# Bias-table loads moved behind the gate projections, and bf16 weight stores issued per eighth of a unit

## The chip, the cores and the metric

The kernel runs on one Trainium2 chip as the same program on all 8 NeuronCores, each on its own eighth of the tokens, with no exchange between cores. The metric is device time in microseconds, of the slowest core. The profile is that of one execution on its slowest core (core 2).

## The reference

One layer of a hybrid decoder on x of shape (4, 8192, 1024), with 16 meta tokens put ahead of each sequence:

```python
u = rms_norm(h, norm_mix_g);  z = u @ w_in          # pool | q | k | v | gate_p | gate_a
pooled = multiscale_pool(z_pool)                    # causal means over 2/4/8/16, minus the token
mixed  = einsum("blgc,gcd->blgd", pooled, pool_w);  y_pool = (mixed * pool_scale) @ w_pool_br
s = q k^T / 8 + bias[t5_bucket(dist)]               # window 128, 16 q heads, 4 kv heads, meta keys, sinks
y_attn = softmax_with_sink(s) v @ w_attn_br
h = h + (sigmoid(z_gp) * y_pool + sigmoid(z_ga) * y_attn) @ w_out
h = h + square(relu(rms_norm(h, norm_mlp_g) @ w_up)) @ w_down
return rms_norm(h, norm_final_g)[:, 16:]
```

The softmax is computed without a running maximum: exp of the scores times exp of the bias. So the kernel needs exp of the two bias tables, `tab_cur` ([128, 4, 512] f32, 1 MB: keys of the query's own block) and `tab_mp` ([128, 8, 1024] f32, 4 MB: meta keys and the block before, in a variant for the first block and one for the others). They are first used in attention.

## The kernel before

**Tiles.** A core has 4096 tokens: eight tiles (`t`) of 512 tokens, four blocks of 128. A tile goes through RMS norm and transposes, the five input projections (pool, q, kv, two gates), pooling and its per-group product (`w_pw`), the pool branch (`w_pb`) beside attention over 16 (block, kv head) items, the attention branch (`w_ab`), the output projection (`w_out`), a second RMS norm, the up projection in four parts, the down projection in four parts, and the final norm. In the first tile only, a prologue of 128 + 16 rows (`x_pro`) goes through the norm and part of the projections too.

**Weights.** They come as 17 units (`UNITS`), 15 of them of 8192 columns (4 MB as f32, 2 MB as bf16), in the order in which the tile uses them, through a ring of three bf16 slots (`wring`, `issue_unit`, line 269). In the first tile, each unit is read as f32 in loads of 1024 columns (512 KB, rows of 4 KB) into four staging buffers (`stg`), cast from there to its slot in eight pieces by ScalarE and VectorE in turn (act, dve, act), and, once all eight are cast, written to a bf16 copy in memory (`wbf`) with one store (line 307). From the second tile on, a unit is one load of the bf16 copy (line 312).

**Order.** Everything is emitted in one program order (class `Prog`); a helper turns reads and writes of named buffers into semaphore waits. Each engine works through its own list in order, and all DMAs are issued by SP in its list's order, so an instruction that waits holds up all behind it on its engine. Casts stand in a list of their own (`WQ["ops"]`): `pump()` (line 260), called ahead of each group of matmuls, emits entries up to one cast, `need()` (line 315) issues units two ahead and emits what the unit at hand still lacks, and `emit_loads()` keeps the loads four ahead of the casts. Attention's products call no pump.

By this count, ahead of the pooling products of the first tile the first four casts of `w_pb` have been emitted and all eight of its loads; casts 4 to 7 of `w_pb` come with the first four pooling groups (pieces 4 and 7 on VectorE, 5 and 6 on ScalarE), the loads of `w_ab` when `w_pw` is asked for, its casts with the `w_pw` products, and those of `w_out` with the `w_pb` products, which stand between the first and the second attention item.

**Tables.** Lines 227 to 237 load `tab_cur` through staging buffers 2 and 3 and `tab_mp` through all four in turn, before the loads of `x_pro` (lines 410 and 411), of the first tile's `x_own` blocks (line 412) and of the first weights. Their exps (lines 229 and 235) are ScalarE's first instructions. The f32 buffer `tmpf` (three parts of 512 columns) is used first in attention (line 590).

Of the kernel before, what the change touches and what calls it, by code (L numbers as in the profile page):

```python
# [9 lines left out]
AF = mybir.ActivationFunctionType  # L10
# [13 lines left out]
NSTG = 4  # L24
# [111 lines left out]
def build_program(nt=NT, taps=None):  # L136
    taps = taps or set()
    nc = bass.Bass("TRN2", target_bir_lowering=False)
    P = Prog(nc)
# [4 lines left out]
    wbf = [nc.dram_tensor(n + "_bf", [128, sz], BF16).ap() for n, sz, _ in UNITS]  # L144
    scl_d = nc.dram_tensor("scl", [128, 24], F32, kind="ExternalInput").ap()
    gfin_d = nc.dram_tensor("gfin", [1, D], F32, kind="ExternalInput").ap()
    tabmp_d = nc.dram_tensor("tab_mp", [128, 8, 1024], F32, kind="ExternalInput").ap()
    tabcur_d = nc.dram_tensor("tab_cur", [128, 4, 512], F32, kind="ExternalInput").ap()
# [17 lines left out]
    tmpf = A("tmpf", [128, 3, TT], F32)  # L166
    PT = A("PT", [128, 3, 3 * TT], BF16)
    Emp = A("Emp", [128, 8, 1024], BF16)
    Ecur = A("Ecur", [128, 4, 512], BF16)
# [5 lines left out]
    wring = A("wring", [128, NSLOT, 8192], BF16)  # L175
    stg = A("stg", [128, NSTG, 1024], F32)
    stgf = stg[:].rearrange("p a b -> p (a b)")
# [33 lines left out]
    def tap(name, ap, reads):  # L211
        if name not in taps:
            return
        shp = list(ap.shape)
        t = nc.dram_tensor("tap_" + name, shp, ap.dtype, kind="ExternalOutput").ap()
        tap_outs[name] = t
        P.dma("sp", "tap_" + name, lambda e, t=t, ap=ap: e.dma_start(out=t, in_=ap), reads=reads)
# [6 lines left out]
          writes=["gfin"])  # L224
    P.dma("sp", "stg0", lambda e: e.dma_start(out=stgf[:, 0:1216], in_=cst_d), writes=[("stg", 0), ("stg", 1)])
    P.op("dve", lambda e: e.tensor_copy(out=cb[:], in_=stgf[:, 0:1216]), reads=[("stg", 0), ("stg", 1)], writes=["cb"])
    P.dma("sp", "stg2", lambda e: e.dma_start(out=stgf[:, 2048:4096], in_=tabcur_d.rearrange("p a b -> p (a b)")),
          writes=[("stg", 2), ("stg", 3)])
    P.op("act", lambda e: e.activation(out=Ecur[:].rearrange("p a b -> p (a b)"), in_=stgf[:, 2048:4096], func=AF.Exp),
         reads=[("stg", 2), ("stg", 3)], writes=["Ecur"])  # L230
    si = 0
    for j in range(8):
        P.dma("sp", f"stg{si}", lambda e, j=j, si=si: e.dma_start(out=stg[:, si, :], in_=tabmp_d[:, j, :]),
              writes=[("stg", si)])
        P.op("act", lambda e, j=j, si=si: e.activation(out=Emp[:, j, :], in_=stg[:, si, :], func=AF.Exp),
             reads=[("stg", si)], writes=[("Emp", j)])
        si = (si + 1) % NSTG

    W = {"issued": 0}
    cast_rr = [0]  # L240
    WQ = {"loads": [], "ops": [], "li": 0, "ci": 0, "groups_done": 0, "ngroups": 0}

    def wslot_keys(slot):
        return [("ws", slot, p) for p in range(8)]
# [24 lines left out]
    def issue_unit(n):  # L269
        t, u = divmod(n, NU)  # L270
        name, sz, srow = UNITS[u]
        slot = n % NSLOT
        if t == 0:
            pc = sz // 8
            per_load = max(1, 1024 // pc)
            p = 0
            while p < 8:
                npc = min(per_load, 8 - p)
                s = WQ["ngroups"] % NSTG
                WQ["ngroups"] += 1  # L280
                WQ["loads"].append(lambda s=s, u=u, p=p, npc=npc, pc=pc: P.dma(
                    "sp", f"stg{s}",
                    lambda e: e.dma_start(out=stg[:, s, 0:npc * pc], in_=wsrc[u][:, p * pc:(p + npc) * pc]),
                    writes=[("stg", s)]))
                for q in range(npc):
                    piece = p + q
                    src = stg[:, s, q * pc:(q + 1) * pc]
                    dst = wring[:, slot, piece * pc:(piece + 1) * pc]
                    eng = ("act", "dve", "act")[cast_rr[0] % 3]
                    cast_rr[0] += 1  # L290
                    if srow is None:
                        if eng == "act":
                            fn = lambda e, src=src, dst=dst: e.activation(out=dst, in_=src, func=AF.Copy)  # L293
                        else:
                            fn = lambda e, src=src, dst=dst: e.tensor_copy(out=dst, in_=src)
                    else:
                        sc = scl[:, srow * 8 + piece: srow * 8 + piece + 1]
                        if eng == "act":
                            fn = lambda e, src=src, dst=dst, sc=sc: e.activation(out=dst, in_=src, func=AF.Copy, scale=sc)  # L299
                        else:  # L300
                            fn = lambda e, src=src, dst=dst, sc=sc: e.tensor_scalar(out=dst, in0=src, scalar1=sc,
                                                                                    scalar2=None, op0=ALU.mult)
                    WQ["ops"].append((n, lambda eng=eng, fn=fn, s=s, slot=slot, piece=piece: P.op(
                        eng, fn, reads=[("stg", s), "scl"], writes=[("ws", slot, piece)]), q == npc - 1, "cast"))
                p += npc
            if nt > 1:
                WQ["ops"].append((n, lambda u=u, slot=slot, sz=sz: P.dma(
                    "sp", f"wst{u}", lambda e: e.dma_start(out=wbf[u], in_=wring[:, slot, 0:sz]),
                    reads=wslot_keys(slot), writes=[("wbf", u)]), False, "store"))
            emit_loads()  # L310
        else:
            P.dma("sp", f"wld{slot}", lambda e, u=u, slot=slot, sz=sz: e.dma_start(out=wring[:, slot, 0:sz], in_=wbf[u]),
                  reads=[("wbf", u)], writes=wslot_keys(slot))

    def need(t, u):
        n = t * NU + u
# [97 lines left out]
    for t in range(nt):  # L414
# [17 lines left out]
        for (B, src, col) in blocks:  # L432
            rd = ["uTp"] if src is uTp else [("uTb", t % 2, B - B0)]
            for half in range(2):
# [4 lines left out]
                    out=zp[:, zslot(B), half * 512:(half + 1) * 512], in_=bank(bk)),  # L439
                    reads=BK(bk), writes=[("zp", zslot(B), half)])  # L440
        w, wk = need(t, 1)
        w = w.rearrange("p (k c) -> p k c", k=8)
        for c in range(8):
            bk = nextbank()
            mm_group(bk, 8, lambda kc, w=w, c=c: w[:, kc, c * 128:(c + 1) * 128], lambda kc, uTc=uTc: uTc[:, kc, :],
                     reads=uT_r + wk)
            P.op("act", lambda e, bk=bk, c=c: e.activation(out=arena[:, c, :], in_=bank(bk), func=AF.Copy, scale=0.125),
                 reads=BK(bk), writes=[("ar", c)])
        w, wk = need(t, 2)
        w = w.rearrange("p (k c) -> p k c", k=8)  # L450
        if first:
            for p in range(2):
                bk = nextbank()
                mm_group(bk, 8, lambda kc, w=w, p=p: w[:, kc, p * 128:(p + 1) * 128], lambda kc: uTp[:, kc, :],
                         reads=["uTp"] + wk, out=bank(bk)[:, 0:128 + NMETA])
                P.op("dve", lambda e, bk=bk, p=p: e.tensor_copy(out=Kr[:, kslot(0), p, :], in_=bank(bk)[:, 0:128]),
                     reads=BK(bk), writes=[("K", kslot(0), p)])
                P.op("dve", lambda e, bk=bk, p=p: e.tensor_copy(out=KTm[:, p, 0:NMETA], in_=bank(bk)[:, 128:128 + NMETA]),
                     reads=BK(bk) + ["KTm"], writes=[("KTm", p)])
            bk = nextbank()  # L460
            mm_group(bk, 8, lambda kc: uTp[:, kc, 0:128], lambda kc, w=w: w[:, kc, 256:512], reads=["uTp"] + wk,
                     out=bank(bk)[:, 0:256])
            P.op("dve", lambda e, bk=bk: e.tensor_copy(out=Vr[:, kslot(0), :], in_=bank(bk)[:, 0:256]),
                 reads=BK(bk), writes=[("V", kslot(0))])
            bk = nextbank()
            mm_group(bk, 8, lambda kc: uTp[:, kc, 128:128 + NMETA], lambda kc, w=w: w[:, kc, 256:512],
                     reads=["uTp"] + wk, out=bank(bk)[0:NMETA, 0:256])
            P.op("dve", lambda e, bk=bk: e.tensor_copy(out=Vm[0:NMETA, :], in_=bank(bk)[0:NMETA, 0:256]),
                 reads=BK(bk) + ["Vm"], writes=["Vm2"])
        for p in range(2):  # L470
            bk = nextbank()
            mm_group(bk, 8, lambda kc, w=w, p=p: w[:, kc, p * 128:(p + 1) * 128], lambda kc, uTc=uTc: uTc[:, kc, :],
                     reads=uT_r + wk)
            s0 = kslot(B0)
            P.op("dve", lambda e, bk=bk, p=p, s0=s0: e.tensor_copy(
                out=Kr[:, s0:s0 + TB, p, :], in_=bank(bk).rearrange("p (b t) -> p b t", b=TB)),
                reads=BK(bk), writes=[("K", s0 + b, p) for b in range(TB)])
        for b in range(TB):
            bk = nextbank()
            mm_group(bk, 8, lambda kc, b=b, uTc=uTc: uTc[:, kc, b * 128:(b + 1) * 128], lambda kc, w=w: w[:, kc, 256:512],  # L480
                     reads=[("uTb", t % 2, b)] + wk, out=bank(bk)[:, 0:256])
            P.op("dve", lambda e, bk=bk, vs_=kslot(B0 + b): e.tensor_copy(out=Vr[:, vs_, :], in_=bank(bk)[:, 0:256]),
                 reads=BK(bk), writes=[("V", kslot(B0 + b))])
        hoist_st = {}
        for gi in range(2):
            w, wk = need(t, 3 + gi)
            w = w.rearrange("p (k c) -> p k c", k=8)
            for c in range(8):
# [3 lines left out]
                if hoist and ci % 4 == 3:  # L492
# [3 lines left out]
                         reads=uT_r + wk)  # L496
                ch = 8 + gi * 8 + c
                P.op("act", lambda e, bk=bk, ch=ch: e.activation(out=arena[:, ch, :], in_=bank(bk), func=AF.Sigmoid),
                     reads=BK(bk), writes=[("ar", ch)])
        if first:  # L500
            tap("zp", zp[:, 0:5, :], [("zp", s, hf) for s in range(5) for hf in range(2)])
            tap("qt", arena[:, 0:8, :], [("ar", c) for c in range(8)])
            tap("kr", Kr[:], [("K", s, p) for s in (kslot(0), 0, 1, 2, 3) for p in range(2)])
            tap("vr", Vr[:], [("V", s) for s in (kslot(0), 0, 1, 2, 3)])
            tap("ktm", KTm[:], [("KTm", 0), ("KTm", 1)])
            tap("vm", Vm[:], ["Vm2"])
            tap("sg", arena[:, 8:24, :], [("ar", c) for c in range(8, 24)])

        for c in range(8):
# [3 lines left out]
            def pl(e, c=c, g=g, bk=bk, B0=B0):  # L513
                ins = None
                for b in range(TB):
# [10 lines left out]
                 reads=BK(bk), writes=[("ar", 24 + c)])  # L526
        w, wk = need(t, 5)
        w = w.rearrange("p (g k c) -> p g k c", g=4, k=2)
        for g in range(4):
            for oc in range(2):  # L530
# [3 lines left out]
                         reads=[("ar", 24 + 2 * g), ("ar", 25 + 2 * g)] + wk)  # L534
                P.op("act", lambda e, bk=bk, g=g, oc=oc: e.activation(out=bufB[:, 2 * g + oc, :], in_=bank(bk), func=AF.Copy),  # L535
                     reads=BK(bk), writes=[("bB", 2 * g + oc)])
# [88 lines left out]
        for dc in range(8):  # L625
# [3 lines left out]
                     reads=[("ar", c) for c in range(24, 32)] + wk)  # L629
            tf = tmpf[:, 2, :]  # L630
            P.op("dve", lambda e, bk=bk, dc=dc: e.tensor_tensor(out=tf, in0=bank(bk), in1=arena[:, 16 + dc, :], op=ALU.mult),
                 reads=BK(bk) + [("ar", 16 + dc)], writes=[("tmpf", 2)])
            P.op("dve", lambda e, dc=dc: e.tensor_tensor(out=bufB[:, dc, :], in0=tf, in1=arena[:, 8 + dc, :], op=ALU.add),  # L633
                 reads=[("tmpf", 2), ("ar", 8 + dc)], writes=[("bB", dc)])
# [5 lines left out]
        for b in range(TB):  # L640
            for half in range(2):
# [3 lines left out]
                         reads=[("bB", c) for c in range(8)] + wk)  # L645
                hv = hb[:, b, half * 512:(half + 1) * 512]
                P.op("dve", lambda e, bk=bk, hv=hv: e.tensor_tensor(out=hv, in0=hv, in1=bank(bk), op=ALU.add),
                     reads=BK(bk) + [hkey(t, b)], writes=[hkey(t, b)])
# [6 lines left out]
        for j in range(4):  # L655
            w, wk = need(t, 9 + j)
            w = w.rearrange("p (k c) -> p k c", k=8)
            for c8 in range(8):
# [3 lines left out]
                         reads=uT_r + wk)  # L662
                ti = c % 2
                P.op("act", lambda e, bk=bk, ti=ti: e.activation(out=tmpf[:, ti, :], in_=bank(bk), func=AF.Relu),  # L664
                     reads=BK(bk), writes=[("tmpf", ti)])
                P.op("pool", lambda e, c=c, ti=ti: e.tensor_tensor(out=arena[:, c, :], in0=tmpf[:, ti, :],  # L666
                                                                    in1=tmpf[:, ti, :], op=ALU.mult),
                     reads=[("tmpf", ti)], writes=[("ar", c)])
# [22 lines left out]
        for b in range(TB):  # L691
            hk = hkey(t, b)
            for half in range(2):
# [3 lines left out]
                     reads=BK(bk) + [hk], writes=[hk])  # L697
# [7 lines left out]
                 reads=[hk], writes=[skey, "sqj"])  # L705
            P.op("act", lambda e, ss=ss, ln=ln: e.activation(out=ln, in_=ss, func=AF.Ln, scale=1.0 / D, bias=epsT[:]),
                 reads=[skey, "epsT"], writes=[skey])
            P.op("act", lambda e, ln=ln, rs=rs: e.activation(out=rs, in_=ln, func=AF.Exp, scale=-0.5),
                 reads=[skey], writes=[skey])
# [4 lines left out]
                  reads=[hk])  # L714
# [134 lines left out]
```

How the kernel before makes its waits and increments, by code:

```python
                def run(eng):  # L123
                    for waits, fn, key, inc in self.lists[e]:
                        for k, v in waits:
                            eng.wait_ge(sems[k], v)
                        if fn is not None:
                            fn(eng).then_inc(sems[key], inc)
```

## Time and profile before

| | |
|---|---|
| median of 3 runs | 2475.55 us (2465.26 to 2548.71) |
| the profiled execution | 2468.29 us |
| its span (first to last instruction) | 2466.8 us; other cores from 2446.4 |
| TensorE busy | 2155.5 us, 87% |
| ScalarE / VectorE / GpSimd busy | 949.5 / 616.1 / 267.0 us |
| DMA | 372.74 MB, mean 151 GB/s |
| granted TensorE clock, mean | 0.967 of full speed |

The spans are those of one execution, so sums of durations are compared with its 2468.29 us. Busy shares are means over stages with different limits; what a change is worth is read from the stage that it touches. SPq is SP's instruction queue, which here does nothing but issue DMAs; the time of a DMA from issue to landing is given apart from it. In a chain of waits each step is followed back to what released it; "issue" is time in which an engine waited for nothing that the profile shows.

### The profile page before, as it was taken

The numbers are of one execution on the slowest core, as the hardware profiler recorded it, in microseconds if no ns is written. First come the engines' busy times: TensorE is split into PE (matmuls) and PEld (weight loads), VectorE is DVE, ScalarE is ACT, GpSimd is POOL, SyncE is SP. The second block draws the span as 40 slices with busy tenths as digits, with TensorE's granted clock in tenths as the row PEclk, the third lists the DMA queues.
The fourth block names the chain that finished last, engine by engine and source line by source line (L and its number), as shares of the span: only waits on it lengthen the run. The fifth ranks groups of instructions, "written<-read, shape, count | busy, mean of one in ns | idle before, by whom it ended". The sixth has DMA issues, their size and how long they took to land.

```text
span 2466.8 us, 29197 instructions; the slowest of 8 cores (2446.4 to 2466.8 us)
## 1 busy us (share of the span) xinstructions
PE 2155.5 (87%) x10432; PEld 976.6 (40%) x10432; DVE 616.1 (25%) x969; ACT 949.5 (38%) x1379; POOL 267.0 (11%) x262
## 2 busy tenths in 40 slices
PE   0757697798899979998899989998899988999798
PEld 0322343353444434453444434443344534444343
DVE  0214410325103340224302250024402241023401
ACT  4446453354313643155212643145321643124431
POOL 0000041000320005000130004100040002200050
PEclk9989898899999999999999999999999999999999
DMA  6995689630445313551246303452135403443132
GB/s 198 315 288 174 213 259 305 229 145 35 137 141 192 137 69 112 172 187 69 97 143 221 146 35 126 157 187 103 69 142 183 179 35 118 156 162 137 67 116 90
DMA packets 48990, 372.74 MB, mean 151 GB/s; under 512 B 5568, under 2 KB 5568, under 8 KB 32336
## 3 DMA queue, kind: packets, MB, share of 16 engines
q1 hardware_dynamic: 48848, 370.87, 44.0%
q8 instruction: 86, 1.41, 0.2%
q14 instruction: 56, 0.46, 0.1%
HBM read 321.04 MB, written 49.81 MB: 150 GB/s over the span
## 4 chain that ended last, share of the span: by engine, by line
PE 70%; ACT 10%; DMA 9%; issue 5%; DVE 4%; SPq 0%; ACTq 0%; DVEq 0%; POOL 0%; POOLq 0%
PE ps L384 48%; PE ps L684 16%; ACT PT L558 4%; DMA stg<-w_dn 3%; PE ps L580 2%; DVE PT L560 2%; PE ps L582 1%; ACT tmpf L590 1%; ACT sqj L343 1%; PE ps L359 1%; DMA stg<-w_up 1%; DVE PT L563 1%; DMA stg<-w_gp 1%; DMA stg<-w_ab 1%; DMA stg<-w_ga 1%
## 5 line engine op out<-in xcount | busy, mean ns | idle before, releaser
L666 POOL TENSOR_TENSOR arena<-tmpf 128x512 bf16<-128x512 f32 x256 | 266.2, 1041 | 2135.0 <-ACT tmpf L664 2135.0
L684 PE MATMUL ps<-wring,arena 128*128 128x512 bf16 x2048 | 448.5, 382 | 17.3 <-ACT wring L293 9.4
L384 PE MATMUL ps<-uT,wring 128*128 128x512 bf16 x1856 | 419.5, 389 | 23.0 <-ACT wring L299 7.0
L384 PE MATMUL ps<-Emp,wring 128*128 128x512 bf16 x1856 | 410.9, 384 | 4.6 <-DVE Emp L365 4.6
L684 PEld LDWEIGHTS ps<-wring,arena 128*128 128x128 bf16 x2048 | 201.1, 98 | 263.4 <-issue 25.2
L384 PEld LDWEIGHTS ps<-uT,wring 128*128 128x128 bf16 x1856 | 183.9, 100 | 250.1 <-issue 44.8
L384 PEld LDWEIGHTS ps<-Emp,wring 128*128 128x128 bf16 x1856 | 182.3, 99 | 224.7 <-issue 14.0
L664 ACT ACTIVATE tmpf<-ps 128x512 f32<-128x512 f32 x256 | 151.8, 596 | 299.5 <-PE ps L384 280.2
L558 ACT ACTIVATE PT<-ps 128x1536 bf16<-128x1536 f32 x128 | 184.6, 1442 | 146.0 <-PE ps L553 144.6
L384 PE MATMUL ps<-arena,wring 128*128 128x512 bf16 x640 | 152.8, 402 | 26.4 <-DVE arena L594 18.8
L582 PE MATMUL ps<-PT,cb 128*64 128x512 bf16 x384 | 145.2, 378 | 0.0
L359 PE MATMUL ps<-cb,ub 128*128 128x128 bf16 (+1 forms) x528 | 45.2, 239 | 103.5 <-ACT ub L348 102.4
L560 DVE TENSOR_TENSOR PT<-PT,Emp 128x1024 bf16<-128x1024 bf16 x128 | 88.6, 692 | 183.1 <-ACT PT L558 183.1
L384 PE MATMUL ps<-wring,bufB 128*128 128x512 bf16 x512 | 113.5, 383 | 15.7 <-DVE bufB L633 15.7
L696 DVE TENSOR_TENSOR stg<-stg,ps 128x512 f32<-128x512 f32 x32 | 21.9, 685 | 408.0 <-PE ps L684 406.7
L384 PE MATMUL ps<-bufB,wring 128*128 128x512 bf16 x512 | 113.3, 383 | 1.4 <-ACT bufB L535 1.4
L384 PEld LDWEIGHTS ps<-arena,wring 128*128 128x128 bf16 x640 | 64.5, 102 | 110.8 <-issue 46.0
L696 DVE TENSOR_TENSOR h<-h,ps 128x512 f32<-128x512 f32 x32 | 21.9, 685 | 320.0 <-PE ps L684 318.4
L704 ACT ACTIVATE sqj<-stg 128x1024 bf16<-128x1024 f32 x16 | 16.9, 1056 | 214.7 <-DVE stg L696 214.7
L580 PE MATMUL ps<-PT,Vr 128*64 128x512 bf16 x256 | 96.9, 378 | 0.0
L299 ACT ACTIVATE wring<-stg,scl_sb 128x1024 bf16<-128x1024 f32 (+1 forms) x53 | 58.1, 1104 | 88.6 <-DMA stg<-w_up 35.0
L580 PE MATMUL ps<-PT,Vm 128*64 128x512 bf16 x128 | 48.4, 378 | 48.8 <-DVE PT L563 48.2
(82 smaller groups left out, 1803.5 us busy)
## 6 DMA issues: line engine op xcount, KB each, us to landing
wring<-w_up_bf SPq DMA_DIRECT2D x28, 2048.0 KB, 7.9
wring<-w_dn_bf SPq DMA_DIRECT2D x28, 2048.0 KB, 9.2
stg<-w_up SPq DMA_DIRECT2D x32, 512.0 KB, 6.3
stg<-w_dn SPq DMA_DIRECT2D x32, 512.0 KB, 9.8
wring<-w_pool_bf SPq DMA_DIRECT2D x7, 2048.0 KB, 9.6
wring<-w_q_bf SPq DMA_DIRECT2D x7, 2048.0 KB, 8.0
wring<-w_gp_bf SPq DMA_DIRECT2D x7, 2048.0 KB, 11.7
wring<-w_ga_bf SPq DMA_DIRECT2D x7, 2048.0 KB, 8.0
```

The source lines that it names most:

```text
L299: fn = lambda e, src=src, dst=dst, sc=sc: e.activation(out=dst, in_=src, func=AF.Copy, scale=sc)
L343: P.op("act", lambda e: e.activation(out=sqj[0:npart, :], in_=src, func=AF.Square, accum_out=ss), reads=src_key, writes=[skey, "sqj"])
L359: ins = e.transpose(bankbf(b)[:, kc * 128:kc * 128 + npart], u_[:, kc * 128:(kc + 1) * 128], ident[0:npart, 0:npart])
L384: ins = e.matmul(o, lhsT=pairs[kc][0], rhs=pairs[kc][1], start=(kc == 0), stop=(kc == nk - 1))
L558: P.op("act", lambda e: e.activation(out=PT[:, buf, :], in_=ps[:, 0:3 * 512], func=AF.Exp), reads=BK(0) + BK(1) + BK(2), writes=[("PT", bu ...
L560: P.op("dve", lambda e: e.tensor_tensor(out=PT[:, buf, 0:1024], in0=PT[:, buf, 0:1024], in1=Emp[:, var * 4 + kvh, :], op=ALU.mult), reads= ...
L580: e.matmul(bank(bo)[64 * r:64 * r + 64, :], lhsT=vs[j], rhs=rhs, start=(j == 0), stop=(j == 2), tile_position=(0, 64 * r))
L582: ins = e.matmul(bank(bd)[64 * r:64 * r + 64, :], lhsT=ones, rhs=rhs, start=(j == 0), stop=(j == 2), tile_position=(0, 64 * r))
L664: P.op("act", lambda e, bk=bk, ti=ti: e.activation(out=tmpf[:, ti, :], in_=bank(bk), func=AF.Relu), reads=BK(bk), writes=[("tmpf", ti)])
L666: P.op("pool", lambda e, c=c, ti=ti: e.tensor_tensor(out=arena[:, c, :], in0=tmpf[:, ti, :], in1=tmpf[:, ti, :], op=ALU.mult), reads=[("tm ...
L684: ins = e.matmul(bank(bk), lhsT=arena[:, j * 8 + kc, b * 128:(b + 1) * 128], rhs=w[:, kc, half * 512:(half + 1) * 512], start=(j == 0 and ...
L696: P.op("dve", lambda e, bk=bk, hv=hv: e.tensor_tensor(out=hv, in0=hv, in1=bank(bk), op=ALU.add), reads=BK(bk) + [hk], writes=[hk])
```

## The change

Two edits. The loads and exps of the bias tables move from the head of the program to a function, `emit_tables`, that is called in the first tile after the gate projections and before pooling. There, `tab_cur` comes in two halves and `tab_mp` in eight parts, each of 512 KB, all through the first two parts of `tmpf`: each load waits for the exp of the one before. And the store of a unit's bf16 copy becomes eight stores, each entered in the list right behind the cast of its piece (256 KB in rows of 2 KB for the large units); the loads of the later tiles depend on all eight. Nothing that is computed changes.

```diff
-    P.dma("sp", "stg2", lambda e: e.dma_start(out=stgf[:, 2048:4096], in_=tabcur_d.rearrange("p a b -> p (a b)")),
-          writes=[("stg", 2), ("stg", 3)])
-    P.op("act", lambda e: e.activation(out=Ecur[:].rearrange("p a b -> p (a b)"), in_=stgf[:, 2048:4096], func=AF.Exp),
-         reads=[("stg", 2), ("stg", 3)], writes=["Ecur"])
-    si = 0
-    for j in range(8):
-        P.dma("sp", f"stg{si}", lambda e, j=j, si=si: e.dma_start(out=stg[:, si, :], in_=tabmp_d[:, j, :]),
-              writes=[("stg", si)])
-        P.op("act", lambda e, j=j, si=si: e.activation(out=Emp[:, j, :], in_=stg[:, si, :], func=AF.Exp),
-             reads=[("stg", si)], writes=[("Emp", j)])
-        si = (si + 1) % NSTG
+    def emit_tables():
+        tf01 = tmpf[:, 0:2, :].rearrange("p a b -> p (a b)")
+        for kvh2 in range(2):
+            P.dma("sp", "tabc", lambda e, kvh2=kvh2: e.dma_start(
+                out=tf01, in_=tabcur_d[:, 2 * kvh2:2 * kvh2 + 2, :].rearrange("p a b -> p (a b)")),
+                writes=[("tmpf", 0), ("tmpf", 1)])
+            P.op("act", lambda e, kvh2=kvh2: e.activation(
+                out=Ecur[:, 2 * kvh2:2 * kvh2 + 2, :].rearrange("p a b -> p (a b)"), in_=tf01, func=AF.Exp),
+                reads=[("tmpf", 0), ("tmpf", 1)], writes=["Ecur"])
+        for j in range(8):
+            P.dma("sp", "tabc", lambda e, j=j: e.dma_start(out=tf01, in_=tabmp_d[:, j, :]),
+                  writes=[("tmpf", 0), ("tmpf", 1)])
+            P.op("act", lambda e, j=j: e.activation(out=Emp[:, j, :], in_=tf01, func=AF.Exp),
+                 reads=[("tmpf", 0), ("tmpf", 1)], writes=[("Emp", j)])
...
                     WQ["ops"].append((n, lambda eng=eng, fn=fn, s=s, slot=slot, piece=piece: P.op(
                         eng, fn, reads=[("stg", s), "scl"], writes=[("ws", slot, piece)]), q == npc - 1, "cast"))
+                    if nt > 1:
+                        WQ["ops"].append((n, lambda u=u, slot=slot, piece=piece, pc=pc: P.dma(
+                            "sp", f"wst{piece}",
+                            lambda e: e.dma_start(out=wbf[u][:, piece * pc:(piece + 1) * pc],
+                                                  in_=wring[:, slot, piece * pc:(piece + 1) * pc]),
+                            reads=[("ws", slot, piece)], writes=[("wbf", u, piece)]), False, "store"))
                 p += npc
-            if nt > 1:
-                WQ["ops"].append((n, lambda u=u, slot=slot, sz=sz: P.dma(
-                    "sp", f"wst{u}", lambda e: e.dma_start(out=wbf[u], in_=wring[:, slot, 0:sz]),
-                    reads=wslot_keys(slot), writes=[("wbf", u)]), False, "store"))
...
             P.dma("sp", f"wld{slot}", lambda e, u=u, slot=slot, sz=sz: e.dma_start(out=wring[:, slot, 0:sz], in_=wbf[u]),
-                  reads=[("wbf", u)], writes=wslot_keys(slot))
+                  reads=[("wbf", u, p_) for p_ in range(8)], writes=wslot_keys(slot))
...
         if first:
+            emit_tables()
             tap("zp", zp[:, 0:5, :], [("zp", s, hf) for s in range(5) for hf in range(2)])
```

## Rows read from the trace of the kernel before

**Rows 1.** Busy time by stretch: us, engines' busy (instructions), granted clock, DMA share, GB/s.

```profile
0.00:453.47 453.47, 296.58 (x1360) 131.54 (x1360) 105.94 (x170) 205.40 (x265) 34.27 (x38) 0.91 0.80 254
453.47:2466.80 2013.33, 1858.93 (x9072) 845.05 (x9072) 510.14 (x799) 744.05 (x1115) 232.71 (x224) 0.98 0.36 128
```

**Rows 2.** The same view, stretches of the first tile.

```profile
60.00:210.00 150.00, 103.65 (x510) 48.02 (x511) 35.89 (x64) 65.40 (x81) 0.00 (x0) 0.87 0.96 304
260.00:300.00 40.00, 27.27 (x129) 12.63 (x128) 17.83 (x27) 18.10 (x25) 0.00 (x0) 0.86 0.89 302
310.00:450.00 140.00, 113.93 (x498) 49.47 (x495) 18.95 (x23) 53.64 (x74) 32.48 (x31) 0.93 0.94 299
215.00:257.00 42.00, 32.06 (x126) 11.54 (x127) 19.09 (x35) 28.52 (x30) 0.00 (x0) 0.97 0.09 33
```

**Rows 3.** Chain of waits, start of the first tile: start, length, what.

```profile
2.45 12.43 DMA stg<-tab_cur
14.95 1.28 ACT L229
...
25.90 1.06 ACT Emp L235
27.02 0.33 SPq L233
...
27.88 7.60 DMA arena<-x_pro
35.55 1.16 ACT sqj L343 x2
...
53.90 3.22 ACT wring L299 x3
```

**Rows 4.** Timeline, the same stretch: start, length, engine, line, operation.

```profile
1.98 0.42 SPq L225 DMA_DIRECT2D stg<-cst  x1
...
11.80 0.79 DVE L226 CAST cb<-stg 128x1216 bf16<-128x1216 f32 x1 [10.60 <-DMA stg<-cst]
12.67 14.68 SPq L233 DMA_DIRECT2D stg<-tab_mp  x8
```

**Rows 5.** Chain of waits, first tile, around pooling.

```profile
156.82 5.44 DMA stg<-w_pb
...
163.27 0.33 SPq L308
...
163.69 0.38 SPq L283
...
166.41 13.52 DMA stg<-w_ab
```

**Rows 6.** Timeline of ScalarE, first tile, from the last sigmoid to the second attention item.

```profile
156.65 0.58 ACT L498 ACTIVATE arena<-ps 128x512 bf16<-128x512 f32 x1
159.89 2.42 ACT L299 ACTIVATE wring<-stg,scl_sb 128x1024 bf16<-128x1024 f32 x2 [2.66 <-DMA stg<-w_pb]
175.02 1.06 ACT L293 ACTIVATE wring<-stg 128x1024 bf16<-128x1024 f32 x1 [12.71 <-DMA stg<-w_ab]
...
208.17 1.43 ACT L558 ACTIVATE PT<-ps 128x1536 bf16<-128x1536 f32 x1
```

**Rows 7.** DMA issues: out<-in, count, KB each, median us from issue to landing.

```profile
stg<-tab_mp SPq DMA_DIRECT2D x8, 512.0 KB, 7.0
...
scl_sb<-scl SPq DMA_DIRECT2D x1, 12.0 KB, 1.9
...
wring<-w_up_bf SPq DMA_DIRECT2D x28, 2048.0 KB, 7.9
...
wring<-w_pw_bf SPq DMA_DIRECT2D x7, 512.0 KB, 3.4
```

**Rows 8.** All 32 loads of `x_own` (512 KB each, line 399), time to landing.

```profile
DMA to landing us min/median/max: 3.6/4.8/12.3
```

**Rows 9.** Waits of SP's queue, first 450 us: total us, times, longest.

```profile
SPq L126 <- ACT wring L299: 113.4, 44, 44.0
```

## The prediction

> **What bounds the kernel now.** I first split the span at the point where the second token tile begins. The first tile takes 453.47 us with the DMA engines busy 80% of it at 254 GB/s and TensorE busy for 296.58 us; the other seven take 2013.33 us together, some 287.6 us each, with TensorE busy 92% and DMA at 36% [rows 1]. Seven tiles are TensorE's. The first, which reads all weights as f32 and writes them back as bf16, is the transfers'. The change touches only the first, so the question is which wait there ends last.
>
> I then looked at the first tile stretch by stretch [rows 2]. Between 60 and 210 us the DMA engines are 96% busy, between 310 and 450 us 94%, between 260 and 300 us 89%, each near 300 GB/s. From 215 to 257 us, in attention, they are 9% busy: no later unit has been asked for yet. So total bytes set the pace outside attention, and an order of transfers can gain only where the share is below one.
>
> Third, the chain of waits at the start [rows 3]. Everything waits for `tab_cur`, then for `tab_mp` through four staging buffers, then for `x_pro`, which SP issues only at 27.88 us; the first RMS instruction runs at 35.55 us and the first weight casts at 53.90 us, one after another on ScalarE without a stall.
>
> **The change part by part. Start.** The nine table loads and nine exps leave the head of the SP and ScalarE queues. `cst` was issued at 1.98 us and had landed when its cast began at 11.80 us; `tab_cur` (1 MB) behind it landed 3.1 us later, at 338 GB/s [rows 3, 4]. Now `x_pro`, 64 KB and 512 KB, takes its place: 590 KB / 338 = 1.7 us, landing at 13.5 us. The activation table load of 1.28 us still comes first [rows 3], so the first RMS instruction starts at 14.8 us, 20.7 us sooner. If the 590 KB took as long as the 1 MB of `tab_cur`, the row would be at 16.2 us and the gain 19.3; below `cst`'s own landing it can't come, so at most 22.4. The four `x_own` blocks (2 MB) and the first four `w_pool` loads (2 MB, which wait for the `cst` cast until 12.6 us) are in by about 13.5 + 4.2 MB / 300 = 28 us; the chain reaches the casts at 53.9 - 20.7 = 33.2 us. The removed ScalarE work cost nothing beyond this wait. Term: **-20.7 us**, carried through the saturated stretch unchanged.
>
> **Tables.** The same bytes return behind the last gate sigmoid, but as ten loads of 512 KB into one buffer: load k+1 waits for exp k, exp k for load k. SP and ScalarE run in program order. Behind the waiting exps on ScalarE stand two `w_pb` casts, all `w_ab` casts of that engine and the `bufB` copies; behind the waiting loads on SP stand the `w_pb` stores and all `w_ab` loads. VectorE and TensorE finish pooling and the eight `w_pw` products into eight banks, then wait. So this is no hidden loop: its full length goes between two points of the old chain. In the old times: the last `w_pb` load was issued at 156.82 and landed 5.44 us on [rows 5]; the last sigmoid ran at 156.65 us [rows 6]. Table 0 queues behind that load: 162.3 + 524 KB / 300 = 164.0 us. The set switch from sigmoid to exp, 1.28 us, and one exp, 1.06 us, bring it to 166.4 us [rows 3].
>
> One further round is exp 1.06, about 0.06 us to SP's release (25.90 + 1.06 to 27.02 us) [rows 3], the landing of one load that is alone in the queue, and about 0.05 us to the exp. The landing is the unknown. From below: a lone 512 KB load of `w_pw_bf` takes 3.4 us, and the fastest `x_own` load 3.6. From above: the median `x_own` load takes 4.8 us (it follows an output store of the same size), and the old `tab_mp` load 7.0 us with up to four in flight [rows 7, 8]. I take 3.6, since here nothing else is in the queue: a round of 4.77 us, nine rounds 42.9 us, end 209.3 us. Bounds: 3.4 gives 41.1, 4.8 gives 53.7, 7.0 gives 73.5.
>
> By the Trainium skill, "DMA: Bandwidth & Descriptors", section "Anatomy of one DMA", a DMA costs about 2.0 us plus its bytes over 436 GB/s; that is for another issuing path and would make a lone load 3.2 us, the nine rounds about 39 us (an estimate), near the trace's 3.4 to 3.6. The sum does not use it.
>
> **What is late next.** The two `w_pb` casts took 2.42 us from 159.89, to 162.31 us [rows 6]; now from 209.3 to 211.7 us, 49.4 later. SP then has two or three stores to issue before the first `w_ab` load: 212.6 against 163.69 us, 48.9 later [rows 5]. The old load stood behind a 2 MB store and landed at 175.0 us, 11.3 us after its issue [rows 5, 6]. Now only three 256 KB stores are ahead of it in an otherwise empty queue: 1.3 MB / 300 = 4.4 us, plus the 1.9 us that a 12 KB load takes [rows 7]: 6.3, so **5.0 us come back**. From here to the end of the `w_out` casts bytes decide again. The old `w_out` store went out after the casts, in the idle attention stretch; split, half of it (1 MB) stands among the last four loads: 1.05 MB / 300 = **+3.5 us**. Middle: 48.9 - 5.0 + 3.5 = **+47.4 us**. Attention cannot absorb this, for its second exp stands behind the `w_out` casts on ScalarE, until 208.17 us [rows 6].
>
> **Split stores.** One store per unit becomes eight. Each waits for a cast that the load ahead of it in SP's queue already waited for, so no new wait arises; 119 more issues at 0.33 us [rows 5] are 39 us of SP time over the tile, hidden by SP's waits for casts, of which those on one ScalarE line alone are 113.4 us [rows 9]; without that cover, up to 39. At the end, `w_dn3`'s store no longer follows all its loads: again 1 MB goes ahead of the last load, **+3.5 us**. What the spread can gain is the unused DMA share: 4% of 150, 11% of 40 and 6% of 140 us, 19 us at most [rows 2]. What it can cost is rows of 2 KB in place of 16 KB. Beyond the 1.9 us of a tiny load, 512 KB in 4 KB rows takes 1.5 us and 2 MB in 16 KB rows 6.0 [rows 7], the same per byte; no row has 2 KB. If a 2 KB row cost as much as a 4 KB row, each 2 MB would take 6 us more, some 90 us over 15.5 such units; if it cost by bytes, nothing. Two row sizes with one price per byte make me take zero for the cost and, cautiously, zero for the gain.
>
> The rule that speaks against the change stands on the same page, "Rules for kernel authors": at least 1 MiB per DMA, and coalesce small transfers. The trace already streams 512 KB loads at about 300 GB/s with 96% share [rows 2], so several in flight hide the fixed part. By the rule's fixed 2.0 us, paid serially by 119 more stores, it would be some 238 us more; this estimate stands outside the sum.
>
> **Sum.** -20.7 + 47.4 + 3.5 = +30.2 us. The profiled execution took 2468.29 us around a span of 2466.8 [rows 1], 7.3 below the median of the runs shown: 2468.3 + 30.2 = **2498.5 us**, 1.2% longer than its own execution. About 2% is what a measurement of this kernel can tell from no change, so I call this "same", on its slow half.
>
> **Rivals.** (1) *Lone loads are slow.* Other cores share memory, and a single transfer can't hide its latency; for it the old 7.0 us, against it the 3.4 to 3.6 of lone loads. At 7.0 the nine rounds take 73.5 us: 2498.5 + 30.6 = 2529 us, slower by over 2%. It decides from 5.7 us per load on (19 us over nine). Chance 0.11. (2) *2 KB rows make the store traffic dearer.* Place: the saturated stretches. It decides from about 1.25 us per 2 MB unit; at 2 us, 31 us: 2530 us. For it: no 2 KB row is seen; against it: equal prices at 4 and 16 KB. Chance 0.10. The rule on coalescing is this case in its mild form. (3) *The table loop hides.* If pooling and the queued loads covered it, the start's gain would remain with both 3.5 us terms: 2468.3 - 20.7 + 7 = 2455 us. Against it: both queues are in order, and the casts behind decide the chain. Chance 0.04. (4) *The spread fills the idle share*, 19 us at most: 2480 us. Chance 0.13. (5) *The start gains nothing*, since `w_pool` or `x_own` land too late: 2498.5 + 20.7 = 2519 us; against it, the 28 us worked out above. Chance 0.04.
>
> **How the numbers follow.** The forecast holds 0.58, with a range of its own from 2488 to 2512 (3.4 to 4.8 us per load is -2 to +11, the rest 10 either way). The 8 in 10 range takes in cases 4 and 5 and most of 1 and 2: 2476 to 2530. Slower by over 2% is most of cases 1 and 2 and an edge of the forecast: 0.22. Faster by over 2% would need more than the whole start's gain with the loop hidden: 0.02. Same: 0.76.
>
> **What would show it.** After: the first RMS instruction near 15 us and the first weight casts near 33; the last gate sigmoid near 136 us and behind it nine table rounds of 4.8 us each, to 189 us, with DMA share near a third and TensorE idle; the second attention exp near 235 us (208.2 + 26.7); the second tile's start near 484 us; tiles two to eight at 287.6 us as before. A round well over 5.7 us, a share that stays at one while GB/s falls, or a last sigmoid well after 136 us would show which step is wrong.

## The result and the profile after

The changed kernel takes 2510.42 us (median of 10 runs) where the kernel before took 2466.44 us on the same chip: ratio 1.0169, 95% interval 1.0153 to 1.0186, or 41.7 us longer. The medians are of all ten runs and differ by 44.0 us; the ratio leaves out the executions in which the cores of a die ran at a lower granted clock. The forecast was 30.2 us longer. The loss is real, and on this chip below 2%.

The page of the changed kernel (engines' busy time, DMA packets) says that hardly anything was added: TensorE is busy for 2163.2 us where it was 2155.5, bytes are the same, only the packets rose from 48,990 to 66,271, mostly because the stores now have 2 KB rows. The last line below is the kernel before.

```profile
span 2509.4 us, 29410 instructions; the slowest of 8 cores (2484.2 to 2509.4 us)
PE 2163.2 (86%) x10432; PEld 977.8 (39%) x10432; DVE 616.6 (25%) x969; ACT 950.6 (38%) x1380; POOL 268.9 (11%) x262
DMA packets 66271, 372.75 MB, mean 149 GB/s; under 512 B 7488, under 2 KB 9536, under 8 KB 51792
...
DMA packets 48990, 372.74 MB, mean 151 GB/s; under 512 B 5568, under 2 KB 5568, under 8 KB 32336
```

So waiting was added. The chain of waits of the changed kernel in its first tile (start, length, what):

```profile
2.90 10.98 DMA arena<-x_pro
13.96 1.28 ACT L348
15.25 1.16 ACT sqj L348 x2
...
142.03 10.33 DMA tmpf<-tab_cur
152.42 1.28 ACT L233
153.72 1.06 ACT Ecur L233
154.85 3.74 DMA tmpf<-tab_cur
158.72 1.06 ACT Ecur L233
159.85 3.83 DMA tmpf<-tab_mp
...
194.31 4.95 DMA tmpf<-tab_mp
...
204.41 10.82 DMA stg<-w_ab
...
250.61 1.44 ACT PT L564
```

At the head, `x_pro` ends the wait at 13.9 us and the first RMS instruction runs at 15.25 us, where [rows 3] had 35.55. Then the table loop stands on the chain as load, exp, load, exp, each load waiting for the exp ahead of it. Its steps on ScalarE, with what stands around them, in the timeline (line, operation, idle time before it and who ended that):

```profile
33.30 3.21 ACT L302 ACTIVATE wring<-stg,scl_sb 128x1024 bf16<-128x1024 f32 x3
...
141.62 0.60 ACT L503 ACTIVATE arena<-ps 128x512 bf16<-128x512 f32 x1
152.42 1.28 ACT L233 ACT_TABLE_LOAD   x1 [10.21 <-DMA tmpf<-tab_cur]
153.72 1.06 ACT L233 ACTIVATE Ecur<-tmpf 128x1024 bf16<-128x1024 f32 x1
...
178.59 1.06 ACT L239 ACTIVATE Emp<-tmpf 128x1024 bf16<-128x1024 f32 x1 [3.75 <-DMA tmpf<-tab_mp]
...
199.34 1.06 ACT L239 ACTIVATE Emp<-tmpf 128x1024 bf16<-128x1024 f32 x1 [5.10 <-DMA tmpf<-tab_mp]
200.30 2.17 ACT L302 ACTIVATE wring<-stg,scl_sb 128x1024 bf16<-128x1024 f32 x2
211.53 1.06 ACT L296 ACTIVATE wring<-stg 128x1024 bf16<-128x1024 f32 x1 [9.06 <-DMA stg<-w_ab]
```

The rows that answer to [rows 6]: last sigmoid 141.62 (was 156.65), the two `w_pb` casts 200.30 (159.89), first `w_ab` cast 211.53 (175.02), second attention exp 250.61 (208.17). The first is 15.0 us sooner, the last 42.4 us later (the two profiles are of different cores). The same stretch by engine (us, busy time of PE, PEld, DVE, ACT, POOL, granted clock, DMA share, GB/s); the first line is a stretch at the head:

```profile
24.00:34.00 10.00, 3.49 (x29) 2.81 (x30) 2.08 (x3) 9.01 (x17) 0.00 (x0) 1.00 0.09 38
...
160.00:170.00 10.00, 0.00 (x0) 0.00 (x0) 0.00 (x0) 2.11 (x2) 0.00 (x0) 0.52 0.35 105
170.00:180.00 10.00, 0.00 (x0) 0.00 (x0) 0.00 (x0) 2.11 (x2) 0.00 (x0) 0.50 0.35 105
...
210.00:220.00 10.00, 0.00 (x0) 0.00 (x0) 0.70 (x1) 5.00 (x7) 0.00 (x0) 0.50 0.97 255
220.00:230.00 10.00, 1.85 (x5) 0.49 (x6) 0.69 (x1) 5.43 (x8) 0.00 (x0) 0.50 0.89 294
230.00:240.00 10.00, 10.00 (x43) 4.28 (x42) 3.93 (x7) 3.25 (x3) 0.00 (x0) 0.90 0.99 289
```

From 160 to 190 us, in the loop, no engine works but ScalarE, a fifth of the time, and the DMA engines move 105 GB/s in the middle of a tile that needs their 300.

### The profile page after: what moved, and what is told of

It reads as the page before. It is cut to its first block, busy times and chain, and to the rows that moved or that the text cites. A ratio compares the mean times of both kernels' runs of the same rounds, so it can differ in the third digit from the quotient of the medians.

```text
span 2509.4 us, 29410 instructions; the slowest of 8 cores (2484.2 to 2509.4 us)
## 1 busy us (share of the span) xinstructions
PE 2163.2 (86%) x10432; PEld 977.8 (39%) x10432; DVE 616.6 (25%) x969; ACT 950.6 (38%) x1380; POOL 268.9 (11%) x262
## 2 busy tenths in 40 slices
DMA packets 66271, 372.75 MB, mean 149 GB/s; under 512 B 7488, under 2 KB 9536, under 8 KB 51792
## 3 DMA queue, kind: packets, MB, share of 16 engines
q1 hardware_dynamic: 66128, 370.88, 42.8%
## 4 chain that ended last, share of the span: by engine, by line
PE 68%; DMA 12%; ACT 10%; issue 5%; DVE 4%; SPq 1%; ACTq 0%; DVEq 0%
PE ps L389 47%; PE ps L690 16%; ACT PT L564 4%; DMA stg<-w_dn 3%; DMA stg<-w_up 2%; PE ps L586 2%; DVE PT L566 2%; PE ps L588 2%; ACT tmpf L596 1%; DMA tmpf<-tab_mp 1%; PE ps L364 1%; ACT sqj L348 1%; DVE PT L569 1%; DMA stg<-w_out 1%; DMA stg<-w_q 1%
## 5 line engine op out<-in xcount | busy, mean ns | idle before, releaser
L389 PE MATMUL ps<-Emp,wring 128*128 128x512 bf16 x1856 | 410.5, 383 | 4.8 <-DVE Emp L370 4.8
L389 PEld LDWEIGHTS ps<-Emp,wring 128*128 128x128 bf16 x1856 | 182.3, 99 | 224.5 <-issue 13.7
L389 PE MATMUL ps<-arena,wring 128*128 128x512 bf16 x640 | 155.6, 407 | 28.2 <-DVE arena L600 18.9
L588 PE MATMUL ps<-PT,cb 128*64 128x512 bf16 x384 | 145.9, 380 | 0.0
L557 PE MATMUL ps<-arena,KTm 64*128 64x512 bf16 x128 | 48.2, 377 | 97.2 <-ACT bufB L541 76.8
```

Of the source, the lines that this page charges most:

```text
L389: ins = e.matmul(o, lhsT=pairs[kc][0], rhs=pairs[kc][1], start=(kc == 0), stop=(kc == nk - 1))
L557: e.matmul(bank(0), lhsT=KTm[64 * r:64 * r + 64, p, :], rhs=rhs, start=True, stop=True)
L588: ins = e.matmul(bank(bd)[64 * r:64 * r + 64, :], lhsT=ones, rhs=rhs, start=(j == 0), stop=(j == 2), tile_position=(0, 64 * r))
```

## Experiments

One core's points in the first tile differ by several us from another's, so I read them on all eight cores and took the median. Each trace is still one execution, on one of three chips: one had the kernel before again and the early and late tables, one the three buffers, one the other four. Below are the starts, in us, of: the first weight cast, the last gate sigmoid, the first and the last table exp, the first `w_ab` cast, the second attention exp, the first instruction of the final norm of tile 1, and the span.

| kernel | cast | sigmoid | first, last table exp | `w_ab` cast | 2nd exp | norm | span |
|---|---|---|---|---|---|---|---|
| before again | 50.6 | 151.8 | 14.1, 30.6 | 170.1 | 203.0 | 425.5 | 2451.6 |
| changed again | 31.4 | 136.2 | 147.7, 193.3 | 204.5 | 242.1 | 462.8 | 2494.4 |
| tables moved alone, again | 31.6 | 136.5 | 145.9, 190.3 | 204.2 | 237.1 | 458.6 | 2485.9 |
| split stores alone, again | 49.8 | 154.0 | 13.7, 29.9 | 169.7 | 205.4 | 426.7 | 2454.4 |
| changed, no tables | 31.2 | 136.2 | none | 151.6 | 187.6 | 414.3 | 2444.5 |
| changed, three buffers | 30.8 | 137.2 | 149.5, 168.4 | 180.0 | 217.0 | 438.2 | 2467.2 |
| early and late tables, whole stores | 31.5 | 135.2 | 43.5, 199.4 | 154.4 | 187.6 | 410.5 | 2442.4 |

Two traces that differ by a few us in a point show little. In that of the two stores per unit (below) the first tile ended sooner than in that of the kernel before on the same chip, its final norm at 417.0 us against 425.5, though its runs took 3.4 us longer.

Code is shown shortened below, with `...` for what is left out; its comments are mine.

**Theories.** A: the move costs by its serial loop, about as worked out, and the split stores cost some us by themselves. B: the loop costs everything. C: the split stores do most of it.

**Tables moved alone.** The changed kernel with the one store per unit of before:

```diff
-                    if nt > 1:   # store behind each cast
-                        WQ["ops"].append((n, ... P.dma("sp", f"wst{piece}", ...), False, "store"))
+            if nt > 1:
+                WQ["ops"].append((n, ... P.dma("sp", f"wst{u}", ... out=wbf[u], in_=wring[:, slot, 0:sz]), False, "store"))
```

> Only the tables move (to the place that the change gives them); each unit keeps its one store. The changed kernel took 41.7 us more than before (ratio 1.0169), the forecast said 30.2. Theory A (the table loop costs what the working said, with rounds of 5.07 us as the trace after shows, and the 2 MB store of w_pb stands ahead of the first w_ab load again): -20.7 + 48.9 + 2.7 = +31 us, ratio 1.0125. Theory B (the stores are innocent and the loop costs everything): +42 us, 1.017. Theory C (the split stores cause most of the loss): under +20 us, below 1.008.

Ratio 1.0162, interval 1.0137 to 1.0187: 40 us. That is more than A's 31 (1.0125, outside the interval), and near B.

**Split stores alone.** The changed kernel with the table loads and exps back at the head, and no `emit_tables()`:

> Only the stores are split, each eighth behind its cast; the tables stay at the head. Theory A: what the two edits cost adds up, so 42 - 31 = +11 us, ratio 1.0045, of which 7 us are the two terms of 3.5 us that the working had. Theory B: 0 to -5 us, 0.998 to 1.000. Theory C: +20 us or more, above 1.008. The working itself, with no cost of the 2 KB rows: +7 us, 1.003.

Ratio 1.0054 (1.0032 to 1.0077): 13 us, near A's 11. B and C both fall. But 40 + 13 is more than the 41.7 of the whole, measured on another chip; that was tried again below.

**Eight stores, all at the unit's end.**

```diff
+            if nt > 1:
+                for piece in range(8):
+                    WQ["ops"].append((n, ... P.dma("sp", f"wst{piece}", ... [:, piece * pc:(piece + 1) * pc]), False, "store"))
```

> Tables at the head; eight stores of 2 KB rows per unit, but all eight together after the unit's last cast, where the one store stood. Order and bytes are those of before, only the count of DMAs and the row size differ. If short rows or the count cost bandwidth, this one is as slow as the split alone (+7 to +11 us, 1.003 to 1.0045); if the place in the queue is what costs, it is within 2 us of before (0.999 to 1.001).

Ratio 1.0039 (1.0018 to 1.0060), 9.6 us, with the order of before. So the cost goes with the number of DMAs or the length of their rows; no run separates the two.

**Two stores per unit, of 8 KB rows, behind the fourth and the eighth cast**, on a chip on which the kernel before was run and profiled again:

```diff
-                    if nt > 1:
+                    if nt > 1 and piece % 4 == 3:      # one store of four pieces
```

> The kernel before, unchanged, profiled on the same chip as the three below, so that their stretches can be compared with it. Both theories: ratio 1.000, within 0.002; the first tile's final norm near 427 us on the median core, as in the first profile of it.

> Tables at the head; two stores per unit, each of 1 MB with rows of 8 KB, behind the fourth and the eighth cast. It interleaves stores and loads as the split does, at half the grain, but with 30 stores more in place of 119, and rows four times as long. The split alone cost 1.0054 and eight stores at the unit's end 1.0039. If count and row size cost, this is within 0.002 of before; if the place in the queue costs, it is 1.003 to 1.006.

The kernel before: 0.9999 (0.9987 to 1.0011). Halves: 1.0014 (1.0000 to 1.0027), 3.4 us, below the 1.003 expected if the place in the queue cost. So the place is not what costs most; up to 6.6 us remain within the interval.

**Three buffers in the table loop** in place of one, so that three loads are in flight:

```diff
-            P.dma("sp", "tabc", ... out=tf01, ...)
...
+        bufs = [(tf01, ...), (ptf[:, 0:1024], ["ptf0"]), (ptf[:, 1024:2048], ["ptf1"])]     # ptf: PT seen as f32
...
+            buf, keys = bufs[i % 3]
+            P.dma("sp", f"tab{i % 3}", ... out=buf, ...)
```

> The changed kernel, but the ten table loads go through three buffers (tmpf and two parts of PT) in place of one, so three are in flight. If the loop's serial landing is what the move costs, its nine rounds of 5.07 us (45.6 us) shrink to the queue's rate, 524 KB / 300 = 1.75 us each, or to about 2.3 with gaps: 16 to 21 us, so 25 to 30 us come back: +12 to +17 us over before, ratio 1.005 to 1.007. If the time is bound by what stands behind the loop anyway, it stays near 1.017.

Ratio 1.0097 (1.0068 to 1.0126): 24 us over before, where I had expected 12 to 17. In the trace the loop's gain is as expected: from the first to the last exp it takes 18.9 us on the median core, not 45.6, and the second attention exp comes at 217.0, not 242.1 (the changed kernel on another chip). But the traced execution, 2473.82 us, was the fastest of its kernel, 16 us over the median before on that chip; the others took 2481.59 us and more, and where they lose the rest the trace doesn't show. In its timeline the first three exps run back to back; from the first to the last they come 2.2 us apart in the mean:

```profile
153.38 1.06 ACT L245 ACTIVATE Ecur<-tmpf 128x1024 bf16<-128x1024 f32 x1
154.53 1.06 ACT L245 ACTIVATE Ecur<-PT 128x1024 bf16<-128x1024 f32 x1
155.49 1.04 ACT L245 ACTIVATE Emp<-PT 128x1024 bf16<-128x1024 f32 x1
158.66 1.06 ACT L245 ACTIVATE Emp<-tmpf 128x1024 bf16<-128x1024 f32 x1 [2.13 <-DMA tmpf<-tab_mp]
...
173.18 1.06 ACT L245 ACTIVATE Emp<-tmpf 128x1024 bf16<-128x1024 f32 x1 [0.18 <-DMA tmpf<-tab_mp]
```

**The parts again, side by side, and the change without its tables.** Four kernels on one chip; the last leaves out the ten loads and exps (`emit_tables()` is removed and GpSimd fills `Ecur` and `Emp` with ones).

> The changed kernel, unchanged, on the chip of the three below. Both theories: ratio 1.017, within 0.0025.

Ratio 1.0199 (1.0186 to 1.0213).

> Tables moved alone, one store per unit. On other chips the move alone cost 1.0162, the split alone 1.0054, both together 1.0169, so the two do not add up, or one of the figures is the chip's. If the split costs nothing on top of the move: within 0.002 of the changed kernel beside it. If the two add up: 0.004 to 0.005 below it, near 1.012.

Ratio 1.0153 (1.0140 to 1.0167).

> Split stores alone. If their cost is real and belongs to this placement of the tables: 1.004 to 1.007 again. If it was the spread between chips and runs: 1.000 to 1.002.

Ratio 1.0035 (1.0021 to 1.0048): 37.6 + 8.6 = 46.2 us against 49.0 for both, with intervals of some 3 us each way. Here the parts add up, and theory A stands in kind: both edits cost. Its price for the move, 31 us, was too low. The earlier mismatch compared runs on different chips; that the chips made it is not shown. On this chip the change's interval, 1.0186 to 1.0213, takes in 2%.

> The changed kernel without the bias tables: their ten loads and exps are left out and GpSimd sets both tiles to one, so the bias is not applied. The difference to the changed kernel beside it is the price of the table block alone. The working's terms say: 1.28 + 1.06 + nine rounds of 4.77 + the wait for table 0, about 49 us, less the 5 us that come back behind it; with the measured rounds of 5.07, 47 us. So 2.0% below the changed kernel, ratio to before 0.996 to 0.998. The start's own gain is then what stands here: if the 18 us of the start carried through the saturated stretch unchanged, 0.993 to 0.994; if a third of it is lost there, 0.995 to 0.998.

Ratio 0.9978 (0.9946 to 1.0010). The tables' block costs 1.0199 - 0.9978 = 2.2%, or 54 us, some 9 either way by the intervals, and the second attention exp says the same: 242.1 - 187.6 = 54.5 us. The rest of the change, early start and split stores, comes to 5 us less than before, with an interval that takes in zero. The timeline of this kernel shows what follows the last sigmoid when no loop stands there:

```profile
136.80 0.58 ACT L491 ACTIVATE arena<-ps 128x512 bf16<-128x512 f32 x1
140.45 1.15 ACT L290 ACTIVATE wring<-stg,scl_sb 128x1024 bf16<-128x1024 f32 x1 [3.07 <-DMA stg<-w_pb]
...
152.64 1.06 ACT L284 ACTIVATE wring<-stg 128x1024 bf16<-128x1024 f32 x1 [8.04 <-DMA stg<-w_ab]
...
190.99 1.43 ACT L551 ACTIVATE PT<-ps 128x1536 bf16<-128x1536 f32 x1
```

**A version that keeps the early start.** Table loads go where the DMA engines are idle (24 to 34 us in the changed kernel, share 0.09, and attention): `tab_cur` and half of `tab_mp` behind the first four `w_pool` loads into six parts of `arena` that are free until the q projection, the other half in attention through `bufB`, which the `w_pb` products have read by then.

```diff
+        if n == 0:                      # in need(): after the first w_pool loads are issued
+            for i in range(6):
+                tab_load(i)             # six buffers in arena[:, 0:24]
         flush_upto(n)
+        if n == 0:
+            for i in range(6):
+                tab_exp(i)
...
+                if first:               # behind emit_ypool()
+                    tab_load(6)
+                    tab_load(7)
+            if first and 1 <= i <= 4:   # between the first attention items
+                tab_exp(5 + i)
+                if i <= 2:
+                    tab_load(7 + i)
```

> One store per unit as before. The table loads stand behind the x loads and the first four w_pool loads: tab_cur and half of tab_mp through six free parts of arena in the idle stretch of the DMA engines near 25 to 35 us, their exps right behind the w_pool casts; the other half of tab_mp in attention, where the DMA engines are idle, through bufB, their exps between the first five items. No load waits for an exp but two. If the serial loop is what cost and the early start is real: the start's gain of 18 us on the median core, less about 3 us lost up to the last sigmoid, less 4.2 us of exps in attention: -11 us, ratio 0.9955 (0.993 to 0.998). If the early start is eaten by the saturated stretch in any case: 1.000 or above.

> The same with the split stores of the change. If the split's cost of 0.4 to 0.5% adds up wherever the tables stand, this is 0.004 to 0.005 above the run with whole stores, near 1.000. If the split costs nothing and the spread of the other two runs is the chip's, both are the same within 0.002.

Whole stores: 0.9977 (0.9962 to 0.9993); split stores: 0.9967 (0.9953 to 0.9981). Both beat the kernel before, by 6 to 8 us; for the first that is inside the 0.993 to 0.998 expected, at its weak end. Between them the split shows no cost, so the 0.4 to 0.5% doesn't add up wherever the tables stand. The stretches of the first show the idle DMA time filled, at the head and in attention:

```profile
20.00:30.00 10.00, 2.48 (x26) 1.97 (x27) 1.61 (x3) 9.00 (x17) 0.00 (x0) 1.00 1.00 332
30.00:40.00 10.00, 1.93 (x16) 1.42 (x15) 2.79 (x4) 5.56 (x8) 0.00 (x0) 1.00 0.68 214
...
200.00:210.00 10.00, 6.29 (x21) 2.08 (x21) 3.77 (x7) 6.25 (x7) 0.00 (x0) 0.84 1.01 411
```

At the final norm of tile 1 this kernel leads by 15.0 us (410.5 against 425.5 on the median core), at the end by 9.2. From the first output to the first output of the last tile it takes 2011.5 us, the kernel before 2005.7. Of the stretches of 10 us between 430 and 2440 us, 17 to 25 on a core have a granted clock below 0.97, where the kernel before has 15 to 19. Why the later tiles get fewer full-clock stretches isn't settled, and was not tried.

## Why the prediction was right, and where its terms were off

The mechanism was the one that decides. The loop stands on the chain in full, as the price of its block by itself (54 us) and the three buffers (25 us back at the second attention exp) show, and the early start doesn't pay for it. The sum was 11.5 us short: the block was dearer than forecast, and the split stores, priced at nothing but for two terms for their place, cost by themselves. The prediction also held 2% to be what can be told from no change; the measured interval is 0.33% wide, so this loss can be told.

Step by step, on the median core, changed against before. The first column of measurements compares the traces "changed again" and "before again", which are of different chips; the last compares the first traces of the two kernels:

| step | forecast | measured again | first traces |
|---|---|---|---|
| start: first weight cast | -20.7 | -19.2 | -18.2 |
| carried through the saturated stretch | 0 | +3.6 | +6.3 |
| last sigmoid to first `w_ab` cast | +48.9 - 5.0 = +43.9 | 68.3 - 18.3 = +50.0 | +47.7 |
| to the second attention exp | +3.5 | 37.6 - 32.9 = +4.7 | +4.1 |
| to the final norm of tile 1 | +3.5 | 220.7 - 222.5 = -1.8 | +3.7 |
| tiles 2 to 8 | 0 | 2031.6 - 2026.1 = +5.5 | +3.3 |
| sum | +30.2 | +42.8 | +46.9 |

The two pairs agree on the large steps and differ by up to 5.5 us on the small ones, so no small step is shown by one pair. Of the +5.5 in tiles 2 to 8 a part belongs to some cores of one execution: cores 0 to 3 took 2033 us for them, cores 4 to 7 2028.

**Start.** On the core of the profile: first RMS instruction 15.25 us (forecast 14.8), casts 33.30 (33.2).

**The saturated stretch.** "Carried unchanged" was wrong; how far, the 3.6 us don't say, for they compare two chips. Within a chip, from first cast to last sigmoid in the mean of eight cores: with the tables at the head 102.8 us (split alone), with an early start 104.0 to 105.0 (without tables, moved alone, changed). On the other two chips it is 100.9 and 101.3 against 103.7 and 103.9, and 102.7 and 103.6 against 105.4 and 106.5. So 1 to 4 us are lost, with and without tables and with either kind of store. From cast to sigmoid the kernel before moved 299 GB/s in the mean of its cores, the move alone, on the other chip, 292; core 0 of each, first before, then the move alone:

```profile
50.60:151.80 101.20, 78.66 (x409) 38.56 (x416) 21.88 (x42) 45.17 (x59) 0.00 (x0) 0.93 0.95 312
```

```profile
31.50:136.40 104.90, 81.74 (x424) 39.73 (x424) 21.19 (x41) 46.77 (x60) 0.00 (x0) 0.93 0.92 298
```

What lowers the rate after an earlier start stays open.

**The block.** Its 6.1 us beyond the forecast have three parts. From the last sigmoid to the first table exp it took 11.5 us, not 8.7: table 0 stood behind more store traffic than I put there (with whole stores it is 9.4). The nine rounds took 45.6 us, not 42.9: on the profiled core the inner loads landed in 3.59 to 3.83 us, 3.71 in the mean where 3.6 was taken, but the last in 4.95, and what else a round holds beside exp and landing took 0.16 us, not 0.11. SP issues `w_pb` stores right behind that last load; with whole stores, where none is ready, it landed in 3.5 to 3.9 us on every core, with split stores in 4.4 to 4.9 (changed again). From the last exp to the first `w_ab` cast it took 11.2, not 10.7. So rival 1, slow lone loads, is out: behind the first, which queues behind other loads, no load of the loop took more than 5.9 us on any core (changed again, and both traces of the tables moved alone), and most took 3.5 to 3.9. The formula of the Trainium skill ("DMA: Bandwidth & Descriptors", "Anatomy of one DMA"), made for another path, gave 3.2 us as an estimate; the trace's 3.59 to 3.83 decide.

**The stores.** The price of zero for 2 KB rows and 119 more DMAs was a mis-sized term, and the two terms of 3.5 us for the place in the queue had the wrong reason: eight stores in the old place cost 9.6 us, two long-rowed stores in the new place 3.4. That these two terms add up to about what the split cost is luck. The split alone cost 8.6 and 13 us, some 0.55 to 0.85 us for each of 15.5 units of 2 MB. That is rival 2 in size, under the 1.25 us from which it would have decided; whether rows or number cost is open. The packets' own times don't settle it: summed over the first 385 us of the traces, the 2 KB packets took 2.76 to 2.81 us of the 16 engines per MB where a store follows each cast, 3.07 with all eight at the end, and the 16 KB packets of whole stores 2.64 to 2.78. A term at the tile's end doesn't stand out: from the second attention exp to the final norm it took 220.7 to 227.2 us with eight stores per unit and 221.5 to 223.8 with one. Of the split's 8.6 us the median core's first tile shows only 1.2 (426.7 against 425.5, on another chip); where the rest lies the medians don't show.

The Trainium skill ("DMA: Bandwidth & Descriptors", "Rules for kernel authors") asks for at least 1 MiB per DMA and for small transfers to be coalesced. That points the right way here, at 4 to 5.5% of the 238 us that the prediction estimated from the fixed 2.0 us of its section "Anatomy of one DMA", paid in series.

**Rivals 3 to 5.** The loop was not hidden (105 GB/s, TensorE, VectorE and GpSimd idle). The spread brought no gain that shows, for the split alone cost time. The start gained about what it should (-19.2 and -18.2 of -20.7).

## What to carry to other kernels

A transfer that is moved off the head of a queue has to land somewhere; ask what stands behind it there, in order, on the issuing queue and on the engine that consumes it. Ten loads through one buffer cost ten full round trips, not their bytes: here 45.6 us in place of 18.9 with three buffers. Where a tile is bound by transfers, the idle stretches of the DMA engines (here 24 to 34 us and attention) are the places to try first, and a version that used them with spare buffers turned the loss into a gain of 0.2 to 0.3%.

## What was not expected of the hardware

The gain of an early start shrank by 1 to 4 us of some 19 in a stretch that was bound by transfers. Eight stores with 2 KB rows cost about 0.55 to 0.85 us more per 2 MB than one with 16 KB rows, and nothing measurable where the tables were placed in the idle stretches. During the loop TensorE's granted clock fell to 0.50 (1.2 GHz) after it had run out of work near 158 us and stayed there until its products came back near 230 us. The later tiles' length differs by up to about 1 us a tile (2025 to 2032 us for the seven, on the median core) between kernels whose later tiles are the same.
